# A fused encoder layer on eight cores: retention gate, rotary tables, the head of the attention stream and the w_out slots

### What is the reference?

```python
for l in range(DEPTH):                       # DEPTH = 1, D_MODEL = 1024, SEQ = 2048, D_FF = 2816
    h = rmsnorm(x, norm_ffn1[l]) * (1.0 + sc1) + sh1
    x = x + 0.5 * g1 * swiglu(h, ffn1_w1[l], ffn1_w3[l], ffn1_w2[l])
    h = rmsnorm(x, norm_mix[l]) * (1.0 + sc2) + sh2
    x = x + g2 * token_mixing(h, ...)
    h = rmsnorm(x, norm_ffn2[l]) * (1.0 + sc3) + sh3
    x = x + 0.5 * g3 * swiglu(h, ffn2_w1[l], ffn2_w3[l], ffn2_w2[l])

def token_mixing(h, positions, ...):
    z = h @ w_in
    qa, ka, va, qr, kr, vr, ret_gate, merge_a, merge_r = jnp.split(z, split_idx, axis=-1)
    qa = rope_half(rmsnorm(qa, da_q_gain), positions)      # 4 heads x 2 x 64
    ka = rope_half(rmsnorm(ka, da_k_gain), positions)
    lam = exp(sum(lq1 * lk1)) - exp(sum(lq2 * lk2)) + lam_init
    oa = diff_attention(qa, ka, va, lam)                   # softmax(s1) - lam * softmax(s2), times v
    oa = rmsnorm(oa, da_subln) * (1.0 - lam_init)
    qr = retnet_rotate(qr, positions); kr = retnet_rotate(kr, positions) * 64 ** -0.5
    y = retention_forward(qr, kr, vr) + retention_backward(qr, kr, vr)
    y = rmsnorm(y, ret_norm).reshape(b, s, 512) * jax.nn.silu(ret_gate)
    p_a = oa @ w_branch_a
    p_r = y @ w_branch_r
    merged = sigmoid(merge_a + b_merge[0]) * p_a + sigmoid(merge_r + b_merge[1]) * p_r
    return merged @ w_out
```

### What does the change do?

- The retention's norm weight is no longer multiplied into the gate on GpSimd: `pool_rg` and the two SGF buffers are gone, ScalarE's silu writes `SG` in bf16. The weight is now one number per partition (`GRET`, 128 x 1), and `y_copy`, which takes the transposed product from PSUM, multiplies by it.
- The four last products of the rotary tables (SN0, TRS, TAC, TAS) run on GpSimd and not on VectorE.
- The transposes of q, k tiles 14 and 15 of the first pair go to PSUM bank 7, are issued in steps 0 and 1 of the stream, and VectorE copies them. Scores 0 and 1 each wait for their own two banks.
- The lambda and decay computations come later in the stream (steps 1, 3, 5 and 26, 31, 36).
- w_out has three slots, its quarters are numbered 0 to 7 over both halves, the first half's products go in the order of groups 1, 0, the second half's first unit waits for the last residual of the first half only at its third bank, and the reload of x for groups 2, 3 waits for the end of the first half's w_out product.

```diff
@@ -29,7 +29,7 @@
 PA_COLS = {'cT': 8, 'ones': 128, 'bada': 72, 'gains': 24}
-PB_COLS = {'bm': 16, 'dec': 8, 'gsub': 128, 'gret': 128, 'lqk': 256, 'gc': 128, 'gs': 128, 'sgn': 64, 'inv': 64,
+PB_COLS = {'bm': 16, 'dec': 8, 'gsub': 128, 'gret': 1, 'lqk': 256, 'gc': 128, 'gs': 128, 'sgn': 64, 'inv': 64,
@@ -217,7 +217,6 @@
     T1E = view(o + 10 * K, F32, [2, 128]); OE = view(o + 11 * K, F32, [2, 128]); JK = view(o + 12 * K, F32, [2, 128])
-    SGF = [view(161 * K + i * 2 * K, F32, [4, 128]) for i in range(2)]
@@ -226,7 +225,7 @@
     MG = view(152 * K, BF16, [NCH, 1024])
-    WO = [view(168 * K + i * 4 * K, BF16, [NCH, 256]) for i in range(2)]
+    WO = [view(a, BF16, [NCH, 256]) for a in (168 * K, 172 * K, 8 * K)]
@@ -241,7 +240,7 @@
     MWL = [sig('mw_loaded%d' % i) for i in range(4)]
-    WOL = [sig('wout_loaded%d' % i) for i in range(2)]
+    WOL = [sig('wout_loaded%d' % i) for i in range(3)]
@@ -715,23 +714,23 @@
-    def dve_tables_end(dve):
+    def pool_tables_end(pool):
         sgn = pb('sgn').rearrange("p (h d) -> p h d", h=2).unsqueeze(1).broadcast_to([128, NT, 2, 32])
-        dve.wait_ge(ROA.sem, ROA.at('cos'))
-        dve.tensor_tensor(out=SN0, in0=RTS[:, 0].unsqueeze(2).broadcast_to([128, NT, 2, 32]), in1=sgn,
-                          op=ALU.mult).then_inc(ROD.sem, ROD.up('sn0'))
-        dve.tensor_tensor(out=TRS, in0=RTS[:, 1].unsqueeze(2).broadcast_to([128, NT, 2, 32]), in1=sgn,
-                          op=ALU.mult).then_inc(ROD.sem, ROD.up('trs'))
+        pool.wait_ge(ROA.sem, ROA.at('cos'))
+        pool.tensor_tensor(out=SN0, in0=RTS[:, 0].unsqueeze(2).broadcast_to([128, NT, 2, 32]), in1=sgn,
+                          op=ALU.mult).then_inc(ROP.sem, ROP.up('sn0'))
+        pool.tensor_tensor(out=TRS, in0=RTS[:, 1].unsqueeze(2).broadcast_to([128, NT, 2, 32]), in1=sgn,
+                          op=ALU.mult).then_inc(ROP.sem, ROP.up('trs'))
...
-        dve.tensor_tensor(out=TAC.rearrange("p n q h d -> p n (q h) d"),
+        pool.tensor_tensor(out=TAC.rearrange("p n q h d -> p n (q h) d"),
                           in0=RTC[:, 0].unsqueeze(2).broadcast_to([128, NT, 4, 32]), in1=gc,
-                          op=ALU.mult).then_inc(ROD.sem, ROD.up('tac'))
-        dve.wait_ge(ROD.sem, ROD.at('sn0'))
-        dve.tensor_tensor(out=TAS.rearrange("p n q h d -> p n q (h d)"),
+                          op=ALU.mult).then_inc(ROP.sem, ROP.up('tac'))
+        pool.wait_ge(ROP.sem, ROP.at('sn0'))
+        pool.tensor_tensor(out=TAS.rearrange("p n q h d -> p n q (h d)"),
                           in0=SN0.rearrange("p n h d -> p n (h d)").unsqueeze(2).broadcast_to([128, NT, 2, 64]), in1=gs,
-                          op=ALU.mult).then_inc(ROD.sem, ROD.up('tas'))
+                          op=ALU.mult).then_inc(ROP.sem, ROP.up('tas'))
@@ -855,28 +854,18 @@
     def act_rg(act, n):
         act.wait_ge(TZ.sem, TZ.at(('rg', n)))
-        if n >= 2:
-            act.wait_ge(SGP.sem, SGP.at(n - 2))
-        act.activation(out=SGF[n % 2], in_=ps(n % 6), func=AF.Silu).then_inc(
+        if n == 8:
...
+            act.wait_ge(ROP.sem, ROP.at('tac'))
+        act.activation(out=SG[:, n], in_=ps(n % 6).rearrange("p (h v) -> p h v", h=4), func=AF.Silu).then_inc(
...
-    def pool_rg(pool, n):
-        pool.wait_ge(BANK[n % 6].sem, BANK[n % 6].at(('rg', n)))
-        if n == 0:
-            pool.wait_ge(PBL.sem, PBL.at('all'))
-        if n == 8:
...
-            pool.wait_ge(ROD.sem, ROD.at('tac'))
-        pool.tensor_tensor(out=SG[:, n], in0=SGF[n % 2],
-                           in1=GRET.unsqueeze(1).broadcast_to([128, 4, 128]), op=ALU.mult).then_inc(
-            SGP.sem, SGP.up(n))
     def z5(ap):
...
     def qk_bank(pr, n):
-        return (n % 2, 2 + n % 2) if pr == 0 else (6, 7)
+        return (n % 2, 2 + n % 2 if n < NT - 2 else 7) if pr == 0 else (6, 7)
@@ -1051,7 +1040,7 @@
         else:
-            for x in range(4):
+            for x in (2 * J, 2 * J + 1):
@@ -1319,12 +1308,16 @@
         dst = two_places(BF16, 72 * K + a * 1024, 72 * K + b * 1024, 512)
-        copy_to(eng, dst, ps_bf(7, 1024).rearrange("p (c x) -> p c x", c=2)).then_inc(BANK[7].sem, 1)
...
+        eng.tensor_scalar(out=dst, in0=ps_bf(7, 1024).rearrange("p (c x) -> p c x", c=2), scalar1=GRET, scalar2=None,
+                          op0=ALU.mult).then_inc(BANK[7].sem, 1)
     def pe_fill(pe, J):
...
         p = P - 16
+        if J < 2:
+            pe_qk_transpose(pe, 0, NT - 2 + J)
@@ -1364,9 +1357,9 @@
     def act_fill(act, J):
...
         p = P - 16
-        if J == 1:
+        if J == 3:
             act_lam(act)
-        if J == 6:
+        if J == 31:
@@ -1384,12 +1377,16 @@
     def dve_fill(dve, J):
...
         p = P - 16
-        if J == 0:
+        if J < 2:
+            qk_copy(dve, 0, NT - 2 + J)
+        if J == 1:
             dve_lam(dve)
-        if J == 3:
+        if J == 5:
             dve_lam_end(dve)
+        if J == 26:
+            dve.wait_ge(EPD.sem, EPD.at((2, 'sq', 1)))
             dve_decay(dve)
-        if J == 7:
+        if J == 36:
@@ -1492,30 +1489,30 @@
-    def pool_wo(pool, hf, j):
-        sl = j % 2
-        u = hf * 4 + j - 2
-        if u >= 0:
-            pool.wait_ge(WOM.sem, WOM.at((u // 4, (u % 4) * 2 + 1, 1)))
+    def pool_wo(pool, q):
...
+        if q >= 3:
+            hf, d = divmod((q - 3) * 2 + 1, NCH)
+            pool.wait_ge(WOM.sem, WOM.at((hf, d, WORDER[hf][1])))
...
             pool.wait_ge(TZ.sem, TZ.at(('y', 15)))
-        pool.dma_start(out=WO[sl], in_=block_of(wout_d, j, NCH)).then_inc(WOL[sl].sem, WOL[sl].up((hf, j), 16))
+        pool.dma_start(out=WO[q % 3], in_=block_of(wout_d, q % 4, NCH)).then_inc(WOL[q % 3].sem, WOL[q % 3].up(q, 16))
     def pool_merge(pool):
-        pool_wo(pool, 0, 0)
-        pool_wo(pool, 0, 1)
+        for q in range(3):
+            pool_wo(pool, q)
...
             pool_mw(pool, 1, d)
-        for hf, j in ((0, 2), (0, 3), (1, 0), (1, 1)):
-            pool_wo(pool, hf, j)
+        for q in range(3, 7):
+            pool_wo(pool, q)
...
             pool_mw(pool, 1, d)
-        for j in (2, 3):
-            pool_wo(pool, 1, j)
...
+        pool_wo(pool, 7)
...
+    WORDER = {0: (1, 0), 1: (0, 1)}
@@ -1534,9 +1531,6 @@
             b = MBANK[u, w]
-            if i == 16 and w == 'ga':
...
-                pe.wait_ge(RES.sem, RES.at((1, NCH - 1, 1)))
@@ -1561,6 +1555,9 @@
         b = MBANK[u, 'pr']
+        if i == 16:
...
+            pe.wait_ge(RES.sem, RES.at((1, NCH - 1, WORDER[0][1])))
@@ -1572,20 +1569,20 @@
     def pe_wout(pe, hf):
         for d in range(NCH):
-            j, dl = d // 2, d % 2
+            wq, dl = hf * 4 + d // 2, d % 2
             if dl == 0:
-                pe.wait_ge(WOL[j % 2].sem, WOL[j % 2].at((hf, j)))
-            for t in range(2):
+                pe.wait_ge(WOL[wq % 3].sem, WOL[wq % 3].at(wq))
+            for i, t in enumerate(WORDER[hf]):
...
                     pe.wait_ge(MMG.sem, MMG.at((hf, NCH - 1, 2 * hf + t)))
-                q = d * 2 + t
+                q = d * 2 + i
...
                 else:
-                    pe.wait_ge(RES.sem, RES.at((1, (q - 3) // 2, 2 * hf + (q - 3) % 2)))
+                    pe.wait_ge(RES.sem, RES.at((1, (q - 3) // 2, 2 * hf + WORDER[hf][(q - 3) % 2])))
                 for k in range(NCH):
-                    mm = pe.matmul(ps(b), lhsT=WO[j % 2][:, k, dl * 128:(dl + 1) * 128],
+                    mm = pe.matmul(ps(b), lhsT=WO[wq % 3][:, k, dl * 128:(dl + 1) * 128],
@@ -1644,7 +1641,7 @@
             if hf and d == 0:
-                dve.wait_ge(WOM.sem, WOM.at((0, NCH - 1, 1)))
+                dve.wait_ge(WOM.sem, WOM.at((0, NCH - 1, WORDER[0][1])))
@@ -1663,11 +1660,11 @@
         for d in range(NCH):
-            for t in range(2):
+            for i, t in enumerate(WORDER[hf]):
...
                     dve.wait_ge(X2L[g].sem, X2L[g].at('in'))
-                b = wo_bank(d * 2 + t)
+                b = wo_bank(d * 2 + i)
@@ -1679,7 +1676,7 @@
-                sp.wait_ge(MMC.sem, MMC.at((0, NCH - 1, 0)))
+                sp.wait_ge(WOM.sem, WOM.at((0, NCH - 1, WORDER[0][1])))
@@ -1700,10 +1697,9 @@
             pe_rg(pe, n)
-        for n in range(NT + 2):
-            if n < NT:
-                pe_tile(pe, 'qk0', n, n % 2, 512)
-                pe_tile(pe, 'v0', n, 4 + n % 2, 256)
+        for n in range(NT):
+            pe_tile(pe, 'qk0', n, n % 2, 512)
+            pe_tile(pe, 'v0', n, 4 + n % 2, 256)
@@ -1724,11 +1720,10 @@
             act_rg(act, n)
-        for n in range(NT + 2):
-            if n < NT:
-                act_qk_square(act, 0, n)
-                v_copy(act, 0, n)
-                act_qk_rs(act, 0, n)
+        for n in range(NT):
+            act_qk_square(act, 0, n)
+            v_copy(act, 0, n)
+            act_qk_rs(act, 0, n)
@@ -1741,7 +1736,6 @@
                 dve_normed(dve, 'm', g, c)
-        dve_tables_end(dve)
@@ -1757,8 +1751,7 @@
     def pool_mixer(pool):
-        for n in range(NT):
```

(8 more changed lines are left out.)

### Where does the old version spend its time?

One profiled execution on the slowest core, in us unless ns is written; L12 is line 12 of the kernel. 1 busy time (PEld: TensorE's weight loads), 2 busy tenths in 40 slices (PEclk: granted clock), 3 DMA queues, 4 the chain that ended last, 5 costly groups with the idle time before them and its releaser, 6 DMA issues.

```text
span 1782.3 us, 28875 instructions; the slowest of 8 cores (1766.8 to 1782.3 us)
## 1 busy us (share of the span) xinstructions
PE 1627.0 (91%) x10072; PEld 809.4 (45%) x10072; DVE 780.2 (44%) x1510; ACT 643.7 (36%) x975; POOL 277.5 (16%) x362
## 2 busy tenths in 40 slices
PE   0399999999999889999998778989999999999999
PEld 0244444444444345565555444434444444444444
DVE  2544434344455676655666665335532222222211
ACT  1432211222133667777667663204612221211100
POOL 0000101001010650110344431101110010000100
PEclk9999999999999999999999999999999999999999
DMA  9946859766737120000101213744354453733623
GB/s 248 244 107 144 166 138 186 170 143 158 167 78 142 24 32 7 2 2 2 25 2 20 35 21 68 158 128 68 54 95 84 82 89 69 162 71 72 113 68 92
DMA packets 60971, 166.34 MB, mean 93 GB/s; under 512 B 6560, under 2 KB 10784, under 8 KB 60832
## 3 DMA queue, kind: packets, MB, share of 16 engines
q0 software_dynamic: 34416, 92.32, 31.1%
q1 hardware_dynamic: 24240, 67.98, 11.6%
q10 hardware_dynamic: 2176, 4.19, 1.0%
HBM read 240.00 MB, written 16.78 MB: 144 GB/s over the span
## 4 chain that ended last, share of the span: by engine, by line
PE 78%; DVE 6%; issue 5%; DMA 5%; ACT 2%; POOL 1%; ACTq 1%; DVEq 0%; POOLq 0%; SPq 0%
PE pp L535 16%; PE pp L563 16%; PE pp L539 16%; PE pp L843 7%; PE pp L1546 5%; PE pp L1090 5%; PE pp L1061 3%; PE pp L1588 2%; DMA arena<-xT 2%; DMA arena<-w_ada 2%; PE pp L942 1%; PE pp L1560 1%; PE pp L1566 1%; PE pp L335 1%; DVE arena L466 1%
## 5 line engine op out<-in xcount | busy, mean ns | idle before, releaser
L535 PE MATMUL pp<-arena 128*128 128x512 bf16 x1408 | 339.1, 383 | 8.1 <-ACT arena L476 4.1
L539 PE MATMUL pp<-arena 128*128 128x512 bf16 x1408 | 334.9, 381 | 0.0
L563 PE MATMUL pp<-arena 128*128 128x512 bf16 x1408 | 305.0, 379 | 0.0
L632 DVE TENSOR_TENSOR arena<-arena,pp 128x512 bf16<-128x512 f32 x176 | 120.8, 687 | 404.6 <-PE pp L539 392.2
L1071 ACT ACTIVATE arena<-pp 128x1024 bf16<-128x1024 f32 x256 | 251.6, 1023 | 80.1 <-PE pp L1061 78.8
L590 ACT ACTIVATE arena<-pp 128x512 f32<-128x512 f32 x176 | 105.0, 597 | 475.1 <-PE pp L535 475.1
L535 PEld LDWEIGHTS pp<-arena 128*128 128x128 bf16 x1408 | 138.5, 99 | 178.6 <-issue 17.7
L539 PEld LDWEIGHTS pp<-arena 128*128 128x128 bf16 x1408 | 138.4, 98 | 167.9 <-issue 3.7
L563 PEld LDWEIGHTS pp<-arena 128*128 128x128 bf16 x1408 | 137.7, 98 | 167.6 <-issue 2.9
L843 PE MATMUL pp<-arena 128*128 128x512 bf16 (+1 forms) x896 | 184.6, 355 | 9.1 <-ACT arena L860 7.3
L1090 PE MATMUL pp<-arena 128*128 128x129 bf16 x2048 | 162.4, 223 | 5.2 <-DVE arena L1097 5.2
(11 more groups left out here) (138 smaller groups left out, 1341.2 us busy)
## 6 DMA issues: line engine op xcount, KB each, us to landing
arena<-w_ada SPq DMA_DIRECT2D x72, 512.0 KB, 9.0
arena<-f1w POOLq DMA_DIRECT2D x44, 512.0 KB, 9.8
arena<-f2w POOLq DMA_DIRECT2D x44, 512.0 KB, 7.1
x_kept<-arena SPq DMA_DIRECT2D x32, 256.0 KB, 6.7
arena<-x_kept SPq DMA_DIRECT2D x16, 512.0 KB, 11.4
outT<-arena SPq DMA_DIRECT2D x16, 512.0 KB, 4.4
arena<-f1w POOLq DMA_DIRECT2D x16, 384.0 KB, 12.6
arena<-f2w POOLq DMA_DIRECT2D x16, 384.0 KB, 11.2
```

Source lines behind the costliest of these rows:

```text
L535: mm = pe.matmul(ps(2 * q), lhsT=W1s[n][j % 3][:, k, fl * 128:(fl + 1) * 128], rhs=HTG[n][half][:, k, :], start=(k == 0), stop=(k == NCH - 1))
L539: mm = pe.matmul(ps(2 * q + 1), lhsT=W3s[n][j % 3][:, k, fl * 128:(fl + 1) * 128], rhs=HTG[n][half][:, k, :], start=(k == 0), stop=(k == N ...
L563: mm = pe.matmul(ps(4 + half), lhsT=W2s[n][j % 2][:, f, dl * 128:(dl + 1) * 128], rhs=GT[n][:, f, half * 512:(half + 1) * 512], start=(f = ...
L632: dve.tensor_tensor(out=GT[n][:, f, half * 512:(half + 1) * 512], in0=SL[n][q], in1=ps(2 * q + 1), op=ALU.mult).then_inc(GLU.sem, GLU.up(( ...
```

### What were the times without the change?

| | before |
|---|---|
| time, median of 3 runs | 1789.58 us (1787.07 to 1928.58) |
| time of the profiled execution | 1783.82 us |
| its span, slowest core (core 6) | 1782.3 us (the cores: 1766.8 to 1782.3) |
| mean granted TensorE clock, by core | 0.983 to 0.987 |
| PE busy | 1627.0 us, 91% |
| DVE (VectorE) busy | 780.2 us, 44% |
| ACT (ScalarE) busy | 643.7 us, 36% |
| POOL (GpSimd) busy | 277.5 us, 16% |
| share of the chain that ended last | PE 78%, DVE 6%, issue 5%, DMA 5%, ACT 2%, POOL 1% |
| longest waits of PE by the profile | on DVE before the first FFN (L444) 68.6 us; L1221 20.2; L1061 9.7; L942 8.4; L843 7.3; L1588 on the w_out load 5.3 |

### What happened to the run time?

Run time stayed within half a per cent, down by 0.29%.

The changed kernel took 1780.12 us (median of 7 runs, 1778.96 to 1953.04), the kernel before on the same chips 1786.21 us (median of 7, 1779.77 to 1928.58). The highest run of each fell into a disturbed state of the chip and is left out of the ratio, which is 0.9971, with a 95% interval of 0.9959 to 0.9983. So the change made the kernel faster by about 5 us (0.29% of 1786), where 18.5 us and 1771 us had been forecast. The time itself lies inside the forecast range of 1763 to 1783 us; the gain is under a third of the forecast one.

A forecast was written before the change was run, and what follows sets the result against it. TensorE, busy for 91% of the span, was taken to bound the kernel, so only shorter gaps count: 6.2 + 4.9 + 7.4 = 18.5 us off 1789.6 gives 1771 us, range 1763 to 1783.

The forecast's parts named there:

- Gate tiles: Gate tiles: TensorE's 6.25 us wait for ScalarE's silu, held by a GpSimd-emptied buffer, goes once ScalarE writes SG; 6.2 us.
- its rival: Whole run: denser TensorE work lowers granted clock by 0.01 (18 us), GpSimd slows VectorE's normalising 3 us; 1793 us, no separate chance.
- The estimate of GpSimd's own time: Gate stage: four rotary products, 6144 elements per partition, take GpSimd 17.6 us at the gate products' rate, done before first rotation.
- Head of the stream: Stream start: scores need only banks the last rotation leaves at 658.71, not 663.64; two transposes fit into stream gaps; 4.9 us.
- small work on engines with idle time: Moved lambda and decay work and the scaled copy: counted as small work on idle engines, with no term in the sum.
- w_out: w_out product: gaps of 1.85, 4.44 and 1.11 us go with new order, third slot and later wait; 7.4 us.
- all on TensorE's path: Sum over gate tiles, stream head and w_out: 18.5 us, all claimed to lie on TensorE's path.

### Why was the prediction wrong?

The prediction summed stretches in which TensorE stands still, at three places, to 18.5 us and gave 1771 us (1763 to 1783). The time was 1780.1 us and the ratio 0.9971 (0.9959 to 0.9983), some 5 us. The sign was right, but the gain is under a third of the sum; that the time lies in the range is owed to the range's width, and in part to the base: the sum started from 1789.6 us, the kernel before took 1786.2 beside the changed one.

The main cause is that two moves of the change cost 8.6 us (rotary products on GpSimd) and 7.3 us (reload of x behind the w_out product), about what the change had won at these two places, 9.1 and 6.9 us. With these two moves alone put back the kernel ran at 0.9897 of before, interval 0.9869 to 0.9925 (13 to 23 us). That this is the very ratio of the forecast 18.5 us is partly luck: the gates then gained 9.1 us where 6.2 were forecast, and of the 4.9 us at the head of the stream some 3 were left at exponential 64.

**Gate tiles, 6.2 us forecast, 0.5 us gained.** This step failed: that GpSimd's rotary products "can begin when the sines are ready, while VectorE still normalises, so I expect them done before the first rotation needs them". They were done in time (592.75 us), but the step asked only when they end and not what they do to the engine beside them. While they ran, four of VectorE's normalising products took 1.88, 2.48, 4.30 and 4.30 us instead of 0.69 us each; the longest are about the length of one of GpSimd's long products (4.25 us). The modulated blocks, the silu behind them and TensorE waited: a gap of 6.66 us in place of the old 6.25, and 4 us at a granted clock of 0.57 behind it. The gap that was to go did go, and this one took its place. With the four products back on VectorE alone the kernel took 0.9918 (0.9887 to 0.995) of before and the gate stage 66.3 instead of 74.9 us. The effect could be read before: with GpSimd's gate product beside them, pairs of these products took 1.8 to 1.9 us against 1.40 when it was idle. VectorE's timeline of the kernel before:

```profile
579.92 1.40 DVE L466 TENSOR_TENSOR arena<-arena 128x512 f32<-128x512 f32 x2 [4.90 <-ACT arena L476]
...
586.32 1.87 DVE L466 TENSOR_TENSOR arena<-arena 128x512 f32<-128x512 f32 x2 [0.41 <-ACT arena L476]
```

The prediction had the effect in its rival, at 3 us and with the clock as the larger part; it was 8.6 us and the largest single loss. The Trainium skill, SBUF — State Buffer, Who interferes with whom, says that a VectorE instruction with two SBUF inputs contends with a GpSimd instruction that reads SBUF, and that the one that comes second is blocked until the other ends. The trace agrees: both kinds have two SBUF inputs, and VectorE's longest product is as long as GpSimd's.

The estimate of GpSimd's own time was too high: 17.6 us from the gate products' rate, 12.8 us measured with overlap and 11.5 us without. Part of the reason stands in the kernel before: of the eight gate products in 11.74 us one took 3.18 us beside a product of VectorE, the others 1.26 (count, then minimum, median and maximum ns):

```profile
L870 POOL TENSOR_TENSOR arena<-arena x8: 1257/1263/3179, 601.8 to 612.3; 128x512 bf16<-128x512 f32 x8
```

At 1.26 us for 512 elements the sum would be 15.1 us; that the longer products take less per element (3.80 us for 2048) is the rest. But even 11.5 us is too slow for the place: with the products on GpSimd and held back until VectorE was done, the gap was 4.77 us and the ratio 0.9972 (0.9958 to 0.9985), as gate silu 8 waited for the third of them.

**Head of the stream, 4.9 us forecast, 4.9 us gained at the first exponential, 2.5 us left at exponential 64.** That the first scores can start once the last rotation has left its banks, with two transposes moved into the stream, held; what it left out is what the earlier stream meets next. The loads of the second pair's weights start when they did before, so four of eight cores waited 1.5 to 3.0 us for `w_qk`, and 1.9 us (mean) of the gain was gone by exponential 8. With those weights loaded ahead of the value weights, in a single run, exponentials 2 to 8 took as little time as before the change (11.69 us against 11.75). The moved decay work, which the prediction called small work on engines with idle time, costs 2.3 us at its new place (steps 26 to 36) and nearly the same where it stood; with it alone put back the kernel took 0.9974 (0.9959 to 0.9988) of before.

**w_out, 7.4 us forecast, 6.9 us gained, 7.3 us given back.** The gaps went as forecast: the product runs 28.07 us without one. The step that failed is the sum, "all on TensorE's path", which left out a line of the diff: the reload of x for groups 2 and 3 now waits for the end of the w_out product. Its 4 MB then share full DMA engines (share 1.03 and 1.00 of 1200 to 1220 us) with the weights of merge unit 20, for which every core waited 4.0 to 6.6 us; in and behind this gap the clock was at its lower level for 5 us in the mean of the cores. With the reload alone put back to its old place the kernel took 0.9938 (0.9915 to 0.9961) of before and merge units 18 to 24 their old 32.2 us, while the w_out product kept its 28.07 us: the later reload had not been needed.

**The clock.** The prediction's rival had the granted clock fall by 0.01 in the whole run from denser work (its terms, 1771 + 18 + 3, give 1792 us and not 1793). It didn't fall: 0.983 to 0.988 by core after, 0.983 to 0.987 before. With the two costly moves put back, where TensorE's work is denser still, it rose to 0.988 to 0.994. In the gate tiles and the merge it fell within gaps and rose again in dense work.

The stages account for the result only roughly: in the two profiles the mean of the cores' spans fell by 2.1 us, and the part ahead of the change was 1.9 us slower, which leaves 3.9 us from the gates on, inside the interval of the timed ratio (3.0 to 7.3 us). Both are single executions.

### What carries over to other kernels?

Before work is moved to GpSimd, look at which VectorE instructions run beside it, and whether the trace already shows them longer beside GpSimd's work than alone; ask what the move delays, not only when the moved work is done. A diff is priced line by line: a changed wait of a transfer moves megabytes to another time, and the question is what is loaded there and how much slack it has. When a stage is made to start earlier, the loads it needs must start earlier too, or the gain ends at the first of them.

### What did the runs show of the hardware?

- GpSimd and VectorE products, all with two SBUF inputs, took turns: a VectorE product of 0.69 us, begun 0.5 us after GpSimd's of 4.25 us, ended 0.5 us after it and so took 4.30 us. GpSimd's took 2.44 and 4.25 us beside them against 1.99 and 3.80 us alone.
- The 128x2048 f32 product took 3.80 us on GpSimd and 2.28 us on VectorE, the 128x1024 one 1.99 and 1.22 us.
- In gaps of 6.66 us (gate tiles) and 6.59 us (wait for `w_br`) TensorE's clock fell, and it was still at the lower level for some us of work behind them (granted 0.57 over 595 to 599 us, 0.67 over 1220 to 1230 us); the first 16 matmuls after the latter took 5.82 us where 3.62 us is usual. Behind the gap of 1.38 us that was left with the rotary products on VectorE no core was at the lower level in this stage.
